# A decoder block on eight cores: every second weight block issued by ScalarE on a second DMA queue

### What does this kernel compute?

```python
xn = rms_norm(h, norm1_w)                       # h = x: (1, 512, 1024) float32
proj = xn @ w_in + b_in
u, v, q, k, vg, r, g_lr, gate_a, gate_b = jnp.split(proj, split_points, axis=-1)
ya = chunked_sgu(jax.nn.gelu(u), jax.nn.gelu(v), sgu_ln_w, sgu_ln_b, sgu_w, sgu_b)
gk = jax.nn.log_sigmoid(g_lr @ w_gk2 + b_gk) / 16.0
yb = gla(q, k, vg, gk, r, gla_norm_w)           # gated linear attention, 4 heads
merged = sigmoid(gate_a) * (ya @ w_branch_a) + sigmoid(gate_b) * (yb @ w_branch_b)
h = h + merged @ w_out
xn2 = rms_norm(h, norm2_w)
h = h + (silu(xn2 @ w_ffn_gate) * (xn2 @ w_ffn_up)) @ w_ffn_down   # d_ff = 2816
return rms_norm(h, final_norm_w)
```

### What does the change do?

SyncE issues the even blocks and ScalarE the odd ones, each on its own hardware queue. At its start ScalarE issues blocks 1, 3, 5, 7, 9, 11 and 13 without a wait. For the later odd blocks its waits for `block_used` become `load_freed(first, last)`: the same wait, then the issue of the odd blocks whose slots the blocks `first` to `last` have freed. Five such points are added where ScalarE did not wait for `block_used` before. No block changes its size, slot or place in `ORDER`.

```diff
+        def load(eng, b):
+            name, i = ORDER[b]
+            slot = RING[b][0]
+            if name[0] == "k":
+                eng.dma_start(raw[slot][:, 0:BLK // 2], kstream[int(name[1])]).then_inc(landed[slot], 16)
+            elif b == N_BLKS - 1:
...
+            else:
+                eng.dma_start(raw[slot][:, :], wstream[STORED.index((name, i))]).then_inc(landed[slot], 16)
+
+        def freed_by(first, last):
+
+            return [b for b in range(1, N_BLKS, 2) if RING[b][1] is not None and first <= RING[b][1] <= last]
...
         def _(sp):
...
-            for b in range(10):
-                load(b)
-            for b in range(10, N_BLKS):
-                load(b)
+            for b in range(N_BLKS):
+                if b % 2 == 0:
+                    if RING[b][1] is not None:
+                        sp.wait_ge(block_used, RING[b][1] + 1)
+                    load(sp, b)
...
         def _(a):
+            def load_freed(first, last):
+                a.wait_ge(block_used, last + 1)
+                for b in freed_by(first, last):
+                    load(a, b)
+
+            for b in range(1, SLOTS - 1, 2):
+                load(a, b)
             a.wait_ge(consts_set, 2)
...
-            used(a, "q", 1)
+            load_freed(0, AT["q", 1])
...
-            used(a, "u1", 1)
+            load_freed(AT["q", 1] + 1, AT["u1", 1])
...
-            used(a, "r1", 1)
+            load_freed(AT["u1", 1] + 1, AT["r1", 1])
...
+                if n == 1:
+                    load_freed(AT["r1", 1] + 1, AT["v1", 1])
...
-            used(a, "ga1", 1)
+            load_freed(AT["v1", 1] + 1, AT["ga1", 1])
...
-            used(a, "gb1", 1)
+            load_freed(AT["ga1", 1] + 1, AT["gb1", 1])
...
+            load_freed(AT["gb1", 1] + 1, AT["a1", 1])
...
-                    used(a, "vg1", 1)
+                    load_freed(AT["a1", 1] + 1, AT["vg1", 1])
...
+            load_freed(AT["vg1", 1] + 1, AT["b1", 1])
...
+            load_freed(AT["b1", 1] + 1, AT["o", 3])
...
-            used(a, "gate1", 1)
+            load_freed(AT["o", 3] + 1, AT["gate1", 1])
...
-            used(a, "gate3", 1)
+            load_freed(AT["gate1", 1] + 1, AT["up1", 1])
+            load_freed(AT["up1", 1] + 1, AT["gate3", 1])
...
-            used(a, "gate5")
+            load_freed(AT["gate3", 1] + 1, AT["up3", 1])
+            load_freed(AT["up3", 1] + 1, AT["gate5", 0])
```

More of the change, by code:

```diff
@@ L243, in lhs_of @@
             return lambda k: t[:, k // 4 * 2 + k % 2, k % 4 // 2, :]
+        def load(eng, b):
[4 more added lines that the diff above has]
+            elif b == N_BLKS - 1:
+                for n, cs in enumerate((slice(0, 2 * HALF), slice(2 * HALF, 3 * HALF), slice(3 * HALF, 4 * HALF))):
+                    eng.dma_start(raw[slot][:, cs], wstream[STORED.index((name, i))][:, cs]).then_inc(last_landed[n], 16)
+            else:
+                eng.dma_start(raw[slot][:, :], wstream[STORED.index((name, i))]).then_inc(landed[slot], 16)
+        def freed_by(first, last):
+            return [b for b in range(1, N_BLKS, 2) if RING[b][1] is not None and first <= RING[b][1] <= last]
         def store(eng, h):
```

### What did one profiled run look like?

One profiled execution on the slowest core, in us unless ns is written; L12 is line 12 of the kernel. 1 busy time (PEld: TensorE's weight loads), 2 busy tenths in 40 slices (PEclk: granted clock), 3 DMA queues, 4 the chain that ended last, 5 costly groups with the idle time before them and its releaser, 6 DMA issues.

```text
span 250.3 us, 3419 instructions; the slowest of 8 cores (246.2 to 250.3 us)
## 1 busy us (share of the span) xinstructions
PE 216.7 (87%) x1502; PEld 133.9 (54%) x1502; DVE 49.7 (20%) x107; ACT 53.1 (21%) x87; POOL 13.8 (6%) x28
## 2 busy tenths in 40 slices
PE   0489999999999999999998959889999996757672
PEld 0474443446567445666786547556666565434341
DVE  0284230548505011602011020220010200000002
ACT  2079200772600216110001040010301010003002
POOL 8300070001000000000000000000000000000000
PEclk9999999999999999999999999999999999999997
DMA  7999999999999999999999999999999999999931
GB/s 136 253 329 344 335 340 338 355 344 344 338 344 300 313 348 344 342 327 347 327 351 340 346 343 344 342 330 315 351 353 327 334 350 344 327 348 342 326 142 42
DMA packets 12343, 79.78 MB, mean 319 GB/s; under 512 B 1503, under 2 KB 1787, under 8 KB 3368
## 3 DMA queue, kind: packets, MB, share of 16 engines
q1 hardware_dynamic: 11832, 78.79, 94.0%
q0 software_dynamic: 352, 0.63, 1.0%
q10 hardware_dynamic: 144, 0.13, 0.3%
HBM read 79.29 MB, written 0.26 MB: 318 GB/s over the span
## 4 chain that ended last, share of the span: by engine, by line
PE 64%; DMA 28%; DVE 3%; ACT 2%; issue 2%; DVEq 0%; ACTq 0%; POOLq 0%
PE acc L668 27%; DMA raw<-wstream 25%; PE acc L729 11%; PE acc L832 6%; PE acc L784 6%; DMA ident<-ident_d 3%; PE acc L857 3%; PE acc L771 1%; PE acc L707 1%; PE acc L752 1%; DVE xt L478 1%; PE acc L681 1%; PE acc L722 1%; PE acc L809 1%; PE acc L945 1%
## 5 line engine op out<-in xcount | busy, mean ns | idle before, releaser
L668 PE MATMUL acc<-raw,hw 128*64 128x256 f32 x320 | 35.6, 381 | 1.3 <-DMA raw<-wstream 1.3
L668 PE MATMUL acc<-raw,xn_own 128*64 128x256 f32 x288 | 33.9, 383 | 0.0
L668 PEld LDWEIGHTS acc<-raw,hw 128*64 128x64 f32 x320 | 22.5, 137 | 13.9 <-DMA raw<-wstream 2.0
L729 PE MATMUL acc<-xt,raw 128*128 128x512 f32 x64 | 28.2, 595 | 0.0
L668 PE MATMUL acc<-raw,act_t 128*64 128x256 f32 x160 | 19.5, 385 | 10.0 <-DMA raw<-wstream 9.2
L668 PEld LDWEIGHTS acc<-raw,xn_own 128*64 128x64 f32 x288 | 19.6, 137 | 11.4 <-issue 1.7
L668 PEld LDWEIGHTS acc<-raw,act_t 128*64 128x64 f32 x160 | 11.2, 136 | 18.0 <-DMA raw<-wstream 11.0
L729 PEld LDWEIGHTS acc<-xt,raw 128*128 128x128 f32 x64 | 12.0, 190 | 15.2 <-issue 14.3
L707 PE MATMUL acc<-ident,xt 128*128 128x128 f32 x32 | 6.5, 387 | 9.9 <-DMA ident<-ident_d 9.7
L784 PE MATMUL acc<-raw,xt 128*128 128x512 f32 x32 | 14.3, 594 | 0.0
L832 PE MATMUL acc<-sc_scaled,xr 128*128 128x256 f32 x64 | 14.1, 381 | 0.0
(11 more groups left out here) (201 smaller groups left out, 195.9 us busy)
## 6 DMA issues: line engine op xcount, KB each, us to landing
raw<-wstream SPq DMA_DIRECT2D x70, 1024.0 KB, 23.8
xt<-x_t SPq DMA_DIRECT2D x4, 512.0 KB, 8.8
raw<-kstream SPq DMA_DIRECT2D x4, 512.0 KB, 16.6
raw<-wstream SPq DMA_DIRECT2D x1, 512.0 KB, 30.8
raw<-wstream SPq DMA_DIRECT2D x2, 256.0 KB, 27.3
swt<-sgu_wt POOLq DMA_DIRECT2D x1, 256.0 KB, 12.0
mask_f<-score_mask POOLq DMA_DIRECT2D x1, 128.0 KB, 10.3
out<-y ACTq DMA_DIRECT2D x1, 128.0 KB, 2.5
```

The source lines that it names most:

```text
L668: mm = pe.matmul(dst[h * T:(h + 1) * T, :], lhs(k), w[:, k, h * DV:(h + 1) * DV], start=(first and k == 0), stop=(last and k == 3), skip_g ...
L729: mm = pe.matmul(bank[B_K[hd]], w[:, k, :], xt[:, k, :], start=(k == 0), stop=(k == KD - 1))
```

### How fast was the old version?

| | before |
|---|---|
| time, median of 2 runs | 250.95 us (250.86 to 251.05) |
| profiled execution | 252.12 us, span 250.3 us on the slowest core (246.2 to 250.3 us) |
| PE busy | 216.7 us (87%) |
| ACT busy | 53.1 us (21%) |
| DVE busy | 49.7 us (20%) |
| moved by DMA | 79.78 MB, mean 319 GB/s |
| GB/s in the first ten slices of 6.26 us | 136 253 329 344 335 340 338 355 344 344 |
| q1 (SyncE's queue) | 78.79 MB, 94.0% of 16 engines' span |
| chain that ended last | PE 64%, DMA 28%, DVE 3%, ACT 2%, issue 2% |
| `xt<-x_t`, 4 of 512 KB | 8.8 us from issue to landing (median) |
| `raw<-wstream`, 70 of 1,024 KB | 23.8 us from issue to landing (median) |

### What was predicted before the run?

The prediction took the stream of weights through the DMA engines as the bound. Its sum was 250.95 us plus about 5 us of idle stream, 256.0 us, with a range of 250.3 to 259.5 us.

### Did it help?

New time over old: 1.070, so slower.

The kernel with two queues takes 269.2 us (median; 268.13 to 269.96 us), against 251.48 us before in the same runs: 1.070 times the time, 95% interval 1.068 to 1.072. It is slower by 17.7 us. In the profiled execution all eight cores are slower, 261.8 to 269.5 us against 246.2 to 250.3 us. A lower clock is not the main reason: core 4, with a mean granted TensorE clock of 0.985, took 265.2 us. The slowest core, core 6, had 0.920; its rows follow.

What follows compares the result with a forecast made beforehand.

Steps and rivals of the forecast that it cites:

- The rule by which the queues share: At the start, xt beside ScalarE's seven first blocks: even sharing, xt 12 us instead of 6, TensorE about 4 us later.
- the size of the gap that follows: Between 58 and 69 us, two blocks, 6.2 us, fill 11 us of the weight stream: about 5 us idle, never regained.
- a term at the end put at nothing: At the kernel's end: the prediction named only two effects on the stream, neither there, and added no time for it.
- the stream of weights is the bound: DMA engines busy from 12 to 234 us; a microsecond of standstill comes back at the end.
- the 33.50 us for raw: At the end of the kernel: read by the prediction as TensorE waiting 33.50 us for raw.
- the issues in ScalarE's gaps are off the path: Up to 168 us: issues moved from SyncE to ScalarE may delay TensorE by 2 us in all, off the path.
- a second queue gives no better rate: Whole weight stream: a better rate would need more than the 350 GB/s seen at best, so it was given little.

### Why was the prediction wrong?

The prediction was 256.0 us, slower by 5 us, with 259.5 us as the upper end; measured were 269.2 us against 251.5 us. The direction and the path (the input late, the slots late, the stream dry) were right. The rule by which the queues share, the size of the gap that follows, and a term at the end put at nothing were wrong. The main cause of the loss is that ScalarE's seven first blocks, started beside the input xt instead of behind it, held xt back and with it the whole chain of TensorE: with those blocks alone put back on SyncE's queue the kernel took 256.9 us, 12.3 of the 17.7 us.

- **That the stream of weights is the bound, and lost transfer time comes back at the end.** Right for the change as a whole. It lost 15.1 us of transfer between 45 and 75 us (171 GB/s against 344 there), and the time grew by 17.7 us. A small gap did not come back in full: with the seven first blocks put back, 5.1 us of transfer were still lost there, and closing that gap too brought 2.4 us; the reason is open. One row was misread: the 33.50 us for raw are one block's time from issue to landing, not a wait of TensorE, whose main matmul line waited for raw 10.5 us in ten waits, none over 1.9 us.
- **That the queues share the engines evenly, so that xt takes 12 instead of 6 us and TensorE starts about 4 us later.** Wrong, and this is the step that failed. The queues have equal numbers of packets, not equal bytes: 153 packets against 154 in 25 to 30 us, but 1.12 MB against 0.56 MB, because a packet of a weight block has 8 KB and one of xt or of the half blocks of k 4 KB. So xt got a third of the hardware queues' bytes where it ran against the whole blocks: its last transfer landed 23.0 us after its issue, TensorE could go on with it at 25.1 us, and all behind it was 11.0 us late. The 6 us were too few as well: on one queue that transfer landed after 13.1 us. With xt loaded in packets of 8 KB, and the rest of the change as it was, TensorE had the last part at 17.3 us, was 4.8 us late on the slowest core, and the kernel took 261.2 us. The Trainium skill, "DMA: Bandwidth & Descriptors", section "Queues, rings and completion order", says that each engine goes round the queues that have work, packet by packet; the counts above agree.
- **That the stream runs dry at about 58 us, because slots come free late and ScalarE reaches its refill for blocks 15, 17 and 19 late, and that this costs 5 us.** The place was about right, the size wrong: 15.1 us. About half of the difference comes from the step above, since a TensorE that is 11 us late frees the first block of q at 67.8 and not at the 60.5 us predicted, and ScalarE issued at 72.4 us and not at 67. But the size was too small by itself: with xt in packets of 8 KB the first block of q was done at 61.2 us and ScalarE issued at 65.9 us, near the times predicted, and still 9.5 us of transfer were lost on the slowest core (4.7 to 9.4 us on the others). There the stream ran short from 54 us on (201 GB/s in 54 to 56 us), 4 us before the time predicted. With blocks 15, 17 and 19 alone put back on SyncE's queue the loss was still 12.5 us (264.1 us); with the seven first blocks put back and these left, the stretch moved 285 GB/s. Both put back closed the hole: 339 GB/s, 254.6 us. The parts do not add up exactly: the late refill is worth 5.1 us with the first blocks as in the change and 2.4 us with them put back.
- **That nothing else touches the end.** Wrong by a missing term. With two queues the last blocks do not land in the order of their use: on six of eight cores three blocks and the last one, instead of one and the last one, are left to multiply after the last wait. Putting the blocks from 57 on back on one queue brought 3.4 us on the change alone (265.8 us) and 3.9 us with the first blocks and the refill put back (250.6 us).
- **That the issues in ScalarE's gaps are off the path.** Right as far as the runs go. With the first blocks, the refill and the blocks from 57 on all on SyncE, ScalarE still issued the odd blocks from 21 to 55, at some 0.4 to 0.7 us each, and the kernel was as fast as before, 0.996 times its time (0.993 to 0.998). The chain that ended last in the change has 2.35 us of ScalarE's issues in it, at 156, 182 and 219 us; that none of it reaches the end there is not shown by itself.
- **That a second queue gives no better rate.** Right: from 80 to 234 us every core of the change moved 337 to 339 GB/s, against 338 to 339 GB/s on one queue. The Trainium skill, "DMA: Bandwidth & Descriptors", section "Issuing engines are not separate DMA queues", says that transfers started by different engines run on the same 16 DMA engines and interleave. The trace agrees: in 25 to 30 us the two queues moved 153 and 154 packets side by side, at 337 GB/s in all.

### What carries over to other kernels?

One queue is also an order: in the runs with one queue the blocks landed one after another as they were issued, and a second queue takes that away at the two places where it counted here, at the start, where the input must come before the weights (12.3 us), and at the end, where the last block sets the finish (3.4 to 3.9 us). Where a second queue is wanted, start it behind the urgent loads, and give the last blocks back to one queue. Before a refill is moved to an engine with other work, look at when that engine reaches the place, and how long the blocks on order last until then.

### What did the runs show of the hardware that was not expected?

In these runs two hardware queues that both have work share the DMA engines by packets and not by bytes, so the queue with the larger packets gets more: 1.12 MB against 0.56 MB in 5 us, with 153 packets of 7.3 KB and 154 of 3.6 KB, and on all eight cores 141 to 156 packets against 143 to 160. Loading xt with 8 KB instead of 4 KB per partition turned the share round while it ran beside blocks of 4 KB, 1.07 MB against 0.54 MB with 146 packets against 149, and brought its last part from 25.1 to 17.3 us without a byte less to move.
